# A transformer-style trunk on eight cores: the second FFN product of the last two passes as one Strassen step

## The diff under test

In passes 2 and 3 the second FFN product of the two streams is one Strassen step: A and B are the two halves of the token columns, the 32 blocks of hidden channels are split into two halves of 16, and the eight output chunks into even and odd ones. Seven products of half size (`M2, M4, M5, M3, M1, M7, M6`, four chunks of 16 matmuls each) replace the sixteen chunks of 32 matmuls. Five of them use a sum or difference of two weight quarters. VectorE makes these sums in passes 0 and 1 while the blocks lie in SBUF, in eight steps a pass, SyncE stores each step (five slices) to DRAM, and passes 2 and 3 load them from there; the other two products load two quarters of the float32 weights. The sums of the hidden activations (`t4, t3, t1, t7, t6`) are made on VectorE in place. ScalarE copies the first products out of PSUM into the output chunks, and VectorE adds or subtracts the later ones (`part_add`), so the squares are now taken of the finished chunk in SBUF. The gain that was multiplied in with the copy out of PSUM moves into the addition to x: one operation per chunk (`scalar_tensor_tensor`) instead of one per two chunks. Stream A is complete after `M7`, so `sums(A)` now stands after the first of the four chunks of `M6`, and the other three, which complete the odd chunks of B, come after it. Three constants share one tensor with the buffer of the weight sums.

```diff
+M2, M4, M5, M3, M1, M7, M6 = range(7)
+SLOT0 = NBLK
+SUMS_OF = {M2: 0, M5: 1, M1: 2, M7: 3, M6: 4}
...
+def block_order(p):
+
+    if p < L:
+        return list(range(NBLK))
+    return [j for j in range(FF2) if j != POOLW] + [SLOT0 + n for n in range(14)] + list(range(GATE0, NBLK))
...
+ODD_EVEN, EVEN_ODD = (1, 3, 5, 7, 0, 2, 4, 6), (0, 2, 4, 6, 1, 3, 5, 7)
...
+    wsum = nc.dram_tensor("wsum", [L, 5, 2, 128, BLK], BF16, kind="Internal").ap()
...
-        BF = sb("BF", [128, 1024], F32)
-        WSB = sb("WSB", [128, 1024], BF16)
-        VB = sb("VB", [128, 1024], F32)
+        SG = sb("SG", [128, 2560], F32)
+        BF, VB = SG[:, 0:1024], SG[:, 1024:2048]
+        WSB = SG[:, 2048:2560].bitcast(BF16)
+        OB = SG[:, :].bitcast(BF16).rearrange("p (s c) -> p s c", s=5)
...
+            def seven(p, i, rows4=range(4)):
+
+                for r in rows4:
+                    if i in (M2, M4, M5):
+                        ends = {M2: (aW(p, 2 * r + 1),), M4: (dW(p, r),), M5: (dW(p, 4 + r),)}[i]
+                    else:
+                        ends = (dW(p, {M3: 9 + 2 * r, M1: 17 + 2 * r, M7: 24 + r, M6: 28 + r}[i]),)
+                    b = block(p, SLOT0 + 2 * i + r // 2)
+                    bk = banks(1, *ends)[0]
+                    tile["W", A, p, 4 * i + r] = [bk]
+                    s, c0 = {M2: (A, 0), M4: (A, 16), M5: (B, 16), M3: (B, 0), M1: (A, 0), M7: (A, 16), M6: (B, 0)}[i]
+                    for k in range(16):
+                        if i == M2:
+                            q.wait_ge(*dF[A](p, k))
+                        elif i == M5:
+                            q.wait_ge(*dF[B](p, 16 + k))
+                        else:
+                            q.wait_ge(*{M4: dT4, M3: dT3, M1: dT1, M7: dT7, M6: dT6}[i](p, k // 4))
+                        at = (r % 2) * 2048 + k * 128
+                        m = e.matmul(PS[:, bk, :], WB[:, b, at:at + 128],
+                                     S[s].u(2 + (c0 + k) // 8, (c0 + k) % 8, OWN0, COLS), start=(k == 0), stop=(k == 15))
+                    m.then_inc(mW.hit(p, 4 * i + r), 1)
...
-                for s, j in ((A, 0), (A, 1), (B, 0), (B, 1), (A, 2), (A, 3), (A, 4), (B, 2), (B, 3), (B, 4),
-                             (A, 5), (A, 6), (A, 7), (B, 5)):
-                    ff2(s, j)
-                sums(A, p, FFO)
-                ff2(B, 6)
-                ff2(B, 7)
+                if p < L:
+                    for s, j in ((A, 0), (A, 1), (B, 0), (B, 1), (A, 2), (A, 3), (A, 4), (B, 2), (B, 3), (B, 4),
+                                 (A, 5), (A, 6), (A, 7), (B, 5)):
+                        ff2(s, j)
+                    sums(A, p, FFO)
+                    ff2(B, 6)
+                    ff2(B, 7)
+                else:
+                    for i in (M2, M4, M5, M3, M1, M7):
+                        seven(p, i)
+                    seven(p, M6, [0])
+                    sums(A, p, FFO)
+                    seven(p, M6, [1, 2, 3])
...
+            def part_copy(p, i, r):
+
+                q.wait_ge(*mW(p, 4 * i + r))
+                src = ps(("W", A, p, 4 * i + r), [(0, TT)])
+                if i == M2:
+                    e.activation(out=S[A].f(FFO_O, 2 * r + 1, OWN0, COLS), in_=src, func=AF.Copy).then_inc(aW.hit(p, 2 * r), 1)
+                    e.activation(out=S[B].f(FFO_O, 2 * r + 1, OWN0, COLS), in_=src, func=AF.Copy, scale=-1.0).then_inc(
+                        aW.hit(p, 2 * r + 1), 1)
+                else:
+                    s, n = ((A, 8) if i == M4 else (B, 12))
+                    e.activation(out=S[s].f(FFO_O, 2 * r, OWN0, COLS), in_=src, func=AF.Copy).then_inc(aW.hit(p, n + r), 1)
...
+                    for r in range(4):
+                        part_copy(p, M2, r)
+                    part_copy(p, M4, 0)
+                    for r in (1, 2, 3):
+                        part_copy(p, M4, r)
+                        squares(A, p, FFO, r - 1)
+                    squares(A, p, FFO, 3)
+                    for r in range(4):
+                        part_copy(p, M5, r)
+                    squares(B, p, FFO, 0, 1, 2, 3)
+                    squares(A, p, FFO, 4, 5, 6, 7)
+                    squares(B, p, FFO, 4)
+                    rsqrt(A, p, FFO)
+                    squares(B, p, FFO, 5)
+                    x_copy(A, p, 0, 1, 2)
+                    squares(B, p, FFO, 6)
+                    x_copy(A, p, 3, 4, 5)
+                    squares(B, p, FFO, 7)
+                    x_copy(A, p, 6, 7)
...
+                if j == FFO and p >= L:
+                    for dc in (d0, d0 + 1):
+                        m = e.scalar_tensor_tensor(out=T.x(dc, a, b), in0=T.f(FFO_O, dc, a, b), scalar=cv(g.l, V_POSTFFN, dc),
+                                                   in1=T.x(dc, a, b), op0=ALU.mult, op1=ALU.add)
+                    m.then_inc(dR[s].hit(p, 4 + d0 // 2), 1)
+                    return
...
+            def t4(p, n):
+                q.wait_ge(*dF[A](p, 16 + 4 * n + 3))
+                t = hidden(A, 16 + 4 * n)
+                e.tensor_tensor(out=t, in0=t, in1=hidden(A, 4 * n), op=ALU.subtract).then_inc(dT4.hit(p, n), 1)
...
+            def part_add(p, i, r):
+
+                q.wait_ge(*mW(p, 4 * i + r))
+                src = ps(("W", A, p, 4 * i + r), [(0, TT)])
+                a0, a1 = (S[A].f(FFO_O, 2 * r + h, OWN0, COLS) for h in range(2))
+                b0, b1 = (S[B].f(FFO_O, 2 * r + h, OWN0, COLS) for h in range(2))
+                if i == M4:
+                    q.wait_ge(*aW(p, 8 + r))
+                    e.tensor_tensor(out=a1, in0=a1, in1=src, op=ALU.add).then_inc(dW.hit(p, r), 1)
...
+                elif i == M3:
+                    q.wait_ge(*aW(p, 12 + r))
+                    e.tensor_tensor(out=b0, in0=b0, in1=src, op=ALU.add).then_inc(dW.hit(p, 8 + 2 * r), 1)
+                    e.tensor_tensor(out=b1, in0=b1, in1=src, op=ALU.add).then_inc(dW.hit(p, 9 + 2 * r), 1)
...
+            def weight_sums(p, *every):
+
+                for n in every:
+                    r, at = n // 2, n % 2 * 1024
+                    if n:
+                        q.wait_ge(s_sum[p], 16 * n)
+                    for j in (FF2 + 2 * r, FF2 + 2 * r + 1):
+                        i = BLOCK_AT[p, j]
+                        q.wait_ge(w_in[i % NWBUF].h, 16 * (i // NWBUF + 1))
+                    u, v = (BLOCK_AT[p, FF2 + 2 * r + h] % NWBUF for h in range(2))
+                    a11, a12 = WB[:, u, at:at + 1024], WB[:, u, 2048 + at:3072 + at]
+                    a21, a22 = WB[:, v, at:at + 1024], WB[:, v, 2048 + at:3072 + at]
+                    e.tensor_tensor(out=OB[:, SUMS_OF[M2], :], in0=a21, in1=a22, op=ALU.add)
+                    e.tensor_tensor(out=OB[:, SUMS_OF[M5], :], in0=a11, in1=a12, op=ALU.add)
+                    e.tensor_tensor(out=OB[:, SUMS_OF[M1], :], in0=a11, in1=a22, op=ALU.add)
+                    e.tensor_tensor(out=OB[:, SUMS_OF[M7], :], in0=a12, in1=a22, op=ALU.subtract)
+                    e.tensor_tensor(out=OB[:, SUMS_OF[M6], :], in0=a21, in1=a11, op=ALU.subtract).then_inc(dSum.hit(p, n), 1)
...
+                    weight_sums(p, 0)
+                    ahead = {(A, 0): 1, (B, 0): 2, (B, 1): 3, (A, 4): 4, (B, 2): 5, (A, 5): 6, (A, 6): 7}
+                    for s, oc in ((A, 0), (A, 1), (B, 0), (B, 1), (A, 2), (A, 3), (A, 4), (B, 2), (B, 3), (B, 4),
+                                  (A, 5), (A, 6), (A, 7)):
+                        if oc % 2 == 0:
+                            o_copy(s, p, FFO, oc)
+                        if oc % 4:
+                            sq_add(s, p, FFO, oc)
+                        if (s, oc) in ahead:
+                            weight_sums(p, ahead[s, oc])
...
+                    for n in range(4):
+                        t4(p, n)
+                    for n in range(4):
+                        t3(p, n)
+                    for n in range(4):
+                        t1(p, n)
+                    for r in range(4):
+                        part_add(p, M4, r)
+                        if r > 1:
+                            sq_add(A, p, FFO, r - 1)
+                    for n in range(4):
+                        t7(p, n)
+                    sq_add(A, p, FFO, 3)
+                    for r in range(4):
+                        part_add(p, M5, r)
+                    for r in range(4):
+                        part_add(p, M3, r)
+                        if r > 1:
+                            sq_add(B, p, FFO, r - 1)
+                    for n in range(4):
+                        t6(p, n)
+                    sq_add(B, p, FFO, 3)
+                    for r in range(4):
+                        part_add(p, M1, r)
+                    for r in range(4):
+                        part_add(p, M7, r)
+                        if r > 1:
+                            sq_add(A, p, FFO, 4 + r - 1)
+                    sq_add(A, p, FFO, 7)
+                    part_add(p, M6, 0)
+                    ffn_mean(A, p)
+                    part_add(p, M6, 1)
```

(153 more changed lines are left out.)

## The computation

```python
D_MODEL, BATCH, SEQ, DEPTH, D_FF = 1024, 4, 4096, 2, 4096
for i in range(DEPTH):
    ...                                    # token mixing block, adds to x
    h = rmsnorm(x, pre_ffn_g[i])
    f = jnp.square(jax.nn.relu(h @ w_ff1[i])) @ w_ff2[i]
    x = x + rmsnorm(f, post_ffn_g[i])
    gate = jax.nn.sigmoid(x @ w_ple_gate[i])
    e = p[i] @ w_ple_proj[i]
    x = x + rmsnorm(gate * e, post_ple_g[i])
```

## Where the time went without the edit

| | |
|---|---|
| time, median of 3 runs | 2074.84 us (2074.12 to 2076.63) |
| span of the profiled execution, slowest core | 2072.9 us (cores 2068.0 to 2072.9) |
| TensorE busy | 2018.4 us, 97% of the span, 10744 matmuls |
| VectorE busy | 1125.1 us, 54% |
| ScalarE busy | 836.4 us, 40% |
| granted TensorE clock, mean of a core | 0.996 to 0.997 |
| chain that ended last, TensorE's share | 88% (line 366 alone 69%) |
| DMA, mean | 88 GB/s moved; 1 MB weight block lands 9.2 us after its issue |

### Profiler output for the unedited kernel

The page is one execution under the profiler, slowest core; times in us unless marked ns, Lnnn a source line. Parts: engine busy times, 40 slices in busy tenths (PEclk is TensorE's granted clock), DMA queues, the critical chain, the costliest instruction groups (busy, mean ns, idle before and its releaser), DMA issues.

```text
span 2072.9 us, 30646 instructions; the slowest of 8 cores (2068.0 to 2072.9 us)
## 1 busy us (share of the span) xinstructions
PE 2018.4 (97%) x10744; PEld 1027.7 (50%) x10744; DVE 1125.1 (54%) x1801; ACT 836.4 (40%) x1338; POOL 81.7 (4%) x155
## 2 busy tenths in 40 slices
PE   6999999999999999999999999999999999999996
PEld 4566656666555444444444444444444444444442
DVE  2667484213865848421576666741177575753137
ACT  4462163212756316321474614531166540742125
POOL 0000000000000000000000000000000000000000
PEclk9999999999999999999999999999999999999998
DMA  9446335444433634645485443434344434345332
GB/s 194 77 66 128 62 62 93 82 77 77 92 62 62 132 62 69 100 72 94 93 215 142 102 74 70 84 69 82 61 102 74 72 82 79 62 74 100 63 70 82
DMA packets 37380, 182.09 MB, mean 88 GB/s; under 512 B 3440, under 2 KB 6640, under 8 KB 19440
## 3 DMA queue, kind: packets, MB, share of 16 engines
q0 software_dynamic: 22768, 147.87, 41.0%
q1 hardware_dynamic: 13920, 31.17, 4.7%
q10 hardware_dynamic: 544, 1.08, 0.2%
HBM read 311.19 MB, written 12.58 MB: 156 GB/s over the span
## 4 chain that ended last, share of the span: by engine, by line
PE 88%; DVE 4%; issue 3%; ACT 3%; DMA 2%; DVEq 0%; ACTq 0%; POOLq 0%; SPq 0%
PE PS L366 69%; PE PS L383 10%; PE PS L450 5%; PE PS L403 1%; DMA WB<-wst 1%; PE PS L491 1%; DVE XA L1274 1%; PE PS L459 1%; ACT U1B L680 1%; ACT U1A L680 1%; PE PS L477 1%; DMA XA<-xT 0%; PE PS L409 0%; DVE XB L1266 0%; DVE U1B L1241 0%
## 5 line engine op out<-in xcount | busy, mean ns | idle before, releaser
L366 PE MATMUL PS<-U0A,WB 128*128 128x512 bf16 (+2 forms) x2304 | 402.0, 334 | 2.3 <-ACT U56A L749 1.7
L366 PE MATMUL PS<-U0B,WB 128*128 128x512 bf16 x1792 | 395.6, 379 | 0.0
L366 PEld LDWEIGHTS PS<-U0A,WB 128*128 128x128 bf16 x2304 | 223.6, 98 | 166.4 <-issue 3.4
L366 PEld LDWEIGHTS PS<-U0B,WB 128*128 128x128 bf16 x1792 | 173.8, 98 | 203.7
L794 ACT ACTIVATE TMP<-PS 128x512 f32<-128x512 f32 (+1 forms) x256 | 150.6, 598 | 238.6 <-PE PS L366 213.2
L680 ACT ACTIVATE U1A<-PS 128x512 f32<-128x512 f32 (+1 forms) x64 | 37.2, 599 | 423.4 <-PE PS L383 216.8
L1533 POOL DMA_DIRECT2D WB<-wst x137 | 72.5, 530 | 1847.9 <-PE PS L366 1272.6
L366 PE MATMUL PS<-U3A,WB 128*128 128x512 bf16 (+1 forms) x640 | 118.2, 338 | 0.0
L366 PE MATMUL PS<-U3B,WB 128*128 128x512 bf16 x512 | 117.7, 379 | 0.0
L1241 DVE TENSOR_TENSOR U1A<-U1A 128x512 bf16<-128x512 f32 (+3 forms) x64 | 44.3, 691 | 98.1 <-ACT U1A L680 98.1
L366 PE MATMUL PS<-U2A,WB 128*128 128x512 bf16 (+1 forms) x480 | 91.6, 338 | 0.0
(11 more groups left out here) (206 smaller groups left out, 2776.8 us busy)
## 6 DMA issues: line engine op xcount, KB each, us to landing
WB<-wst POOLq DMA_DIRECT2D x131, 1024.0 KB, 9.2
WB<-wst POOLq DMA_DIRECT2D x8, 512.0 KB, 5.6
wfold<-WB SPq DMA_DIRECT2D x4, 1024.0 KB, 5.0
outT<-XA SPq DMA_DIRECT2D x16, 256.0 KB, 4.5
outT<-XB SPq DMA_DIRECT2D x16, 256.0 KB, 5.6
WB<-wfold POOLq DMA_DIRECT2D x4, 1024.0 KB, 5.0
XB<-xT SPq DMA_DIRECT2D x4, 512.0 KB, 6.9
U2A<-wsT SPq DMA_DIRECT2D x4, 512.0 KB, 6.3
```

The costliest lines, as they stand in the source:

```text
L366: m = e.matmul(PS[:, bk, 0:w], WB[:, b, k * kstride + fi * 128: k * kstride + (fi + 1) * 128], rhs(k, c0, c0 + w), start=(k == 0), stop=(k ...
```

## A guess before measuring

The prediction took TensorE to bound the kernel: 2074.8 - 27.6 for fewer matmuls + 13 for waits at sums(B) = 2060.2 us, the rest hidden. It predicted 2060 us, range 2050 to 2070.

## On the chip

The kernel now needs 1.2% more time.

The changed kernel takes 2100.55 us (2099.87 to 2102.51), the kernel before 2074.84 us (2074.12 to 2076.63) in the same comparison: a ratio of 1.0124 (95% interval 1.0112 to 1.0137), 1.2% slower.

The account below looks back on a forecast made before the run.

Parts of the forecast that it names:

- Fewer matmuls: In passes 2 and 3 TensorE needs 448 matmuls instead of 512, so 13.8 us per pass go, 27.6 us.
- The sums of the hidden activations and of the weights: Hidden sums of about 1.2 us each hide before their products; weight sums, some 26 us, hide in passes 0 and 1.
- The tail of the last two passes: At each FFN end in passes 2 and 3, TensorE waits 6 to 7 us for sums(B), 13 us in all.
- Stores and block loads have slack: Weight-sum stores in passes 0 and 1 and block loads hide behind other work; no time was added for them.
- The way to a slower time that was named: Late weight-sum stores hold VectorE, PSUM banks and blocks; each of 16 costs TensorE 2.5 us: 2100 us; slower 0.06.

## Review

### Why the prediction was wrong

The forecast was 2060 us (2050 to 2070), a gain; the kernel takes 2100.6 us for 2074.8 before. The main cause is that VectorE, in passes 0 and 1, waits for each store of the weight sums before it makes the next ones: with the same bytes stored in long rows the kernel took 2064.5 us.

- **Fewer matmuls: right.** Each of the last two passes was to lose 64 matmuls of 0.216 us, 13.8 us. It did: the 400 matmuls up to the sum of squares of stream A take 86.3 us without a gap, and TensorE's busy time is down by 16.8 us even with matmuls at the half clock in it. The sums of the hidden activations and of the weights, put at 1.2 us each and 26 us a pass, took 1.22 and 25 us of VectorE and by themselves cost nothing that shows.
- **The tail of the last two passes: the mechanism right, the size short.** VectorE was to make TensorE wait 6 to 7 us at the sum of squares of stream B, because only 48 matmuls cover its work in place of 64. The wait is 6.76 us. Left out was what follows: the granted clock in the 3.6 to 4 us behind the wait is at half (0.50 to 0.53, 1.2 GHz), and the next 24 matmuls take 6.8 to 7.5 us for 5.3. With small waits further on each pass gives back 9.0 to 9.7 us, not 6.5, so the two passes gain 8.9 us and not 14.6. With the Strassen step alone, without sums and stores in passes 0 and 1, the kernel took 2064 to 2065 us, a ratio of 0.995 to the kernel before.
- **"Stores and block loads have slack": wrong, and this decided the sign.** A store of 1280 KB, in rows of 2 KB, lands 10.3 us after its issue (median of one core; 11.4 us on the slowest) and up to 19.8 us. There is one buffer, so eight rounds of sums and the seven landings between them take 110.6 us on the slowest core in pass 1, where the product that should hide them takes 96.7. VectorE, which goes in order, comes late to the last squares of stream A, and TensorE stands 16.7 us for it in pass 0 and 15.9 in pass 1; with the clock at half after that, passes 0 and 1 lose 37.9 us. The step that failed is the term for the store: no landing time was put into the sum at all. The nearest row of before, a 1 MB store in rows of 8 KB, lands in 5.0 us:

```profile
wfold<-WB SPq DMA_DIRECT2D x4, 1024.0 KB, 5.0
```

Scaled to 1280 KB that is 6.3 us, and 8 x 3.1 + 7 x 6.3 = 69 us would have shown the same false slack; the row told nothing of shorter rows beside the weight loads.

- **The way to a slower time that was named was the right one.** Stores that land late were to make VectorE late, at 2100 us, and a slower kernel was given a chance of 0.06. The path differed: TensorE pays not at each of the 16 stores, but once a pass, where the summed lateness meets the sum of squares of stream A; on the slowest core no PSUM bank and no weight block held it up. That 2100 us, 16 times 2.5 us on top of the forecast, meets the measured time is luck.
- **What was shown, and what not.** The sums and stores without the Strassen step make the kernel 1.9% slower. With a fifth of the bytes stored, and all sums still made, it took 2065.2 us. With the same bytes in one row of 10 KB per partition it took 2064.5 us, and the stores landed in 7.4 us in the median of a core that had 10.3. So the landing time is the cause, and the layout of the stored sums in DRAM sets it here; whether by the length of a row alone, or also because a step's rows then lie in one piece, no run separates. Why short rows are so dear stays open. Beside a load of its own core a store is late in both layouts, up to 19.9 us over the eight cores with short rows and 15.3 with long ones. With no other transfer of its core under way it still landed in 5.3 to 9.9 us with short rows (17 stores) and in 4.4 to 5.8 with long ones (32 stores). In the packet records of core 0 a row of 10 KB took 0.39 to 0.40 us in the mean of each store; a row of 2 KB took 0.09 us in the mean of one store and 0.27 in that of another. The Trainium skill, page "DMA: Bandwidth & Descriptors", section "Queues, rings and completion order", says that a DMA engine takes turns between its queues by whole packets. The counts of this case, 656 packets for a store in short rows and 144 in long ones, would fit that, as fewer packets wait for fewer turns beside a load; no run here shows the turns, and they would not explain the stores that were late with no load of their core under way.

With its stores in long rows this change takes 2064.5 us, close to the 2060 us of the prediction. The two last passes give back 5.7 us more than was put in (18.7 for 13), 3.5 of them in the 24 matmuls at the slower clock after each wait.

### What to carry to other kernels

A transfer that other work waits for, through one buffer, is priced as a loop: every making and every landing between two of them, against the time it must hide in, with the landing taken for its own row length and beside the transfers that run then, not from a store with longer rows elsewhere in the profile. Lay scratch data in DRAM out for the side that is waited for, here the store, and let the side with slack gather short rows. Add the slower clock after a wait to the wait. Two other cures suggest themselves, a second buffer, and the eighth step behind the addition that the bound engine waits for; no run tried them.

### What the runs showed that was not expected

- The layout of the rows in DRAM made 36 us of 2100: with five rows of 2 KB a partition VectorE waited 133.6 us for its stores on one core, with one row of 10 KB 28.4 us. The loads that then had to gather four rows of 2 KB a partition cost TensorE nothing that shows: they landed in 5.6 us in the median of that core, for 6.1 in rows of 8 KB.
- After a wait of 6.8 us in an otherwise unbroken stream of matmuls TensorE's granted clock was at half, which cost another 1.4 to 2.1 us in the 24 matmuls that followed.
